# A new order of steps in a normalization, and of the split of weights into high and low parts, in a two-block transformer kernel

**Profiler page.** The page is one execution under the profiler, slowest core; times in us unless marked ns, Lnnn a source line. Parts: engine busy times, 40 slices in busy tenths (PEclk is TensorE's granted clock), DMA queues, the critical chain, the costliest instruction groups (busy, mean ns, idle before and its releaser), DMA issues. The chain is left out here.

```text
span 1320.5 us, 21948 instructions
## 1 busy us (share of the span) xinstructions
PE 1292.3 (98%) x7792; PEld 1162.6 (88%) x7792; DVE 861.7 (65%) x1576; ACT 685.9 (52%) x1361; POOL 489.6 (37%) x571
## 2 busy tenths in 40 slices
PE   8999999999999999999999999999999999999998
PEld 7999877989999988888999898889889989888887
DVE  4666765799999833364556677557987777533454
ACT  4666744545555522245666777535455555322352
POOL 5555582256556300036766667410122332000000
PEclk9999999999999999999999999999999999999999
DMA  6222213333333332223211332222323232422221
GB/s 182 73 73 71 74 65 96 96 119 105 100 123 95 110 113 95 86 52 95 68 53 49 74 80 81 96 99 85 107 80 111 81 111 64 173 90 91 76 97 64
DMA packets 120640, 120.65 MB, mean 91 GB/s; under 512 B 22732, under 2 KB 107419, under 8 KB 120562
## 3 DMA queue, kind: packets, MB, share of 16 engines
q1 hardware_dynamic: 118464, 112.92, 27.4%
q0 software_dynamic: 2096, 6.71, 1.6%
q10 hardware_dynamic: 2, 0.00, 0.0%
HBM read 117.52 MB, written 2.10 MB: 91 GB/s over the span
## 5 line engine op out<-in xcount | busy, mean ns | idle before, releaser
L2322 PE MATMUL ps<-h_hi,w_hi 128*128 128x256 f32 (+1 forms) x752 | 239.1, 318 | 0.4 <-ACT ps L1561 0.4
L2324 PE MATMUL ps<-h_hi,w_lo 128*128 128x256 f32 (+1 forms) x752 | 238.5, 317 | 0.0
L2323 PE MATMUL ps<-h_lo,w_hi 128*128 128x256 f32 (+1 forms) x752 | 238.3, 317 | 0.0
L1697 DVE TENSOR_TENSOR w_lo<-w_raw,w_hi 128x512 fp32r<-128x512 f32 x164 | 106.3, 696 | 148.9 <-ACT w_hi L1198 148.8
L1198 ACT ACTIVATE w_hi<-w_raw 128x512 fp32r<-128x512 f32 x164 | 92.5, 620 | 181.7 <-PE ps L2545 158.1
L2541 PE MATMUL ps<-w_hi,st_hi 128*128 128x512 f32 x432 | 171.2, 396 | 0.0
L2545 PE MATMUL ps<-w_hi,st_lo 128*128 128x512 f32 x432 | 170.5, 395 | 0.0
L2543 PE MATMUL ps<-w_lo,st_hi 128*128 128x512 f32 x432 | 170.4, 394 | 0.0
L2408 PE MATMUL ps<-w_hi,h_hi 128*128 128x384 f32 (+2 forms) x528 | 168.4, 329 | 0.4 <-DVE h_lo L1740 0.2
L2410 PE MATMUL ps<-w_hi,h_lo 128*128 128x384 f32 (+2 forms) x528 | 163.5, 320 | 0.0
L2324 PEld LDWEIGHTS ps<-h_hi,w_lo 128*128 128x128 f32 x752 | 142.9, 190 | 9.6
(11 more groups left out here) (267 smaller groups left out, 2968.1 us busy)
## 6 DMA issues: line engine op xcount, KB each, us to landing
w_raw<-in_w_up_dram SPq DMA_DIRECT2D x25, 1024.0 KB, 5.3
w_raw<-in_w_down_dram SPq DMA_DIRECT2D x22, 1024.0 KB, 4.9
w_raw<-in_w_in_dram SPq DMA_DIRECT2D x72, 256.0 KB, 3.5
w_raw<-in_w_gate_dram SPq DMA_DIRECT2D x11, 1024.0 KB, 5.2
w_raw<-in_w_out_dram SPq DMA_DIRECT2D x8, 1024.0 KB, 5.0
w_raw<-in_w_up_dram SPq DMA_DIRECT2D x16, 512.0 KB, 3.6
w_raw<-in_w_in_dram SPq DMA_DIRECT2D x32, 128.0 KB, 2.9
w_raw<-in_w_ple_gate_dram SPq DMA_DIRECT2D x4, 1024.0 KB, 5.0
```

Of the source, the lines that this page charges most:

```text
L1697: dve.tensor_tensor(w_lo[:, slot, q], w_raw[:, slot, q], w_hi[:, slot, q].bitcast(F32), ALU.subtract).then_inc(lo_done, 1)
L2322: pe.matmul(out_, s_hi, m_hi, start=first and n == 0, stop=False, skip_group_check=True)
L2323: pe.matmul(out_, s_hi, m_lo, start=False, stop=False, skip_group_check=True)
L2324: mm = pe.matmul(out_, s_lo, m_hi, start=False, stop=last and n == len(pairs) - 1, skip_group_check=True)
```

**Starting point.**

| | before |
|---|---|
| time, median of 3 | 1322.21 us (1321.73 to 1323.26) |
| profiled execution: time | 1322.21 us |
| profiled execution: span | 1320.5 us |
| TensorE (PE) busy | 1292.3 us, 98% |
| VectorE (DVE) busy | 861.7 us, 65% |
| ScalarE (ACT) busy | 685.9 us, 52% |
| GpSimd (POOL) busy | 489.6 us, 37% |
| granted TensorE clock | 1.000 |

**Computes.**

```python
def second_block(x, p, ln_mix, w_in, ...):
    h = x
    hn = rms_norm_2(h, ln_mix[i])
    z = hn @ w_in[i]
    (q1, q2, k1, k2, va, qf, kf, vf, fg, qc, kc, vc) = jnp.split(z, IN_SPLITS, axis=-1)
    ...   # q and k are normed per head
    o_a = diff_attention(q1, q2, k1, k2, va, lam, subln_gain[i], lam_init)     # probs(q1,k1) - lam * probs(q2,k2)
    o_b = forgetting_attention(qf, kf, vf, log_f)
    o_c = chunk_attention(qc, kc, vc, rel_bias[i])
    h = h + jnp.concatenate([o_a, o_b, o_c], axis=-1) @ w_out[i]
    h = h + conv_gated_mlp(rms_norm_2(h, ln_ffn[i]), ...)
    gate = jax.nn.sigmoid(rms_norm_2(h, ln_ple[i]) @ w_ple_gate[i])
    h = h + (p[i] @ w_ple_proj[i]) * gate
```

**Patch.** Three things. (1) `norm_steps`: the normalization b = 4, which interleaved `post`, `pre` and `turned`, now does `turned` 0 and 1 first, then `post` 2 and 3, `pre` 2 and 3, `hook` 1, and `turned` 2 and 3; b = 2 gets a third hook, between `pre` 2 and `pre` 3, and on VectorE the low part of the second half-load is cut in two: its first piece stays within `post` 3, its second goes to the new hook. (2) In the second mixer, from half-load 12 on, the second `split_lo` and the `split_rest` come one slot later, and so do the `split_rest` of half-load 2 and of the first output weights. (3) In the first mixer, `PV` of map 7 comes five slots after its last scores in place of seven.

```diff
--- before.py
+++ after.py
@@ -86,12 +86,10 @@
     if b == 0:
         return [("pre", 0), ("pre", 1), ("hook", 0), ("turned", 0), ("pre", 2), ("turned", 1), ("pre", 3), ("turned", 2),
                 ("turned", 3)]
-    first = [("post", 0), ("post", 1), ("pre", 0), ("pre", 1), ("hook", 0)]
-    if b == 4:
-        return first + [("post", 2), ("turned", 0), ("post", 3), ("pre", 2), ("turned", 1), ("pre", 3), ("turned", 2),
-                        ("hook", 1), ("turned", 3)]
-    return first + [("turned", 0), ("turned", 1), ("post", 2), ("post", 3), ("hook", 1), ("pre", 2), ("pre", 3),
-                    ("turned", 2), ("turned", 3)]
+    late = {2: [("hook", 1), ("pre", 2), ("hook", 2), ("pre", 3)], 4: [("pre", 2), ("pre", 3), ("hook", 1)]}\
+        .get(b, [("hook", 1), ("pre", 2), ("pre", 3)])
+    return [("post", 0), ("post", 1), ("pre", 0), ("pre", 1), ("hook", 0), ("turned", 0), ("turned", 1), ("post", 2),
+            ("post", 3)] + late + [("turned", 2), ("turned", 3)]
 
 
 def columns(chunk):
@@ -162,10 +160,10 @@
 
     def low_parts(load, n, shared):
 
-        for i, later in enumerate((0, 0) if shared else (0, 1, 2, 2)):
+        for i, later in enumerate((0, 1, 2, 2)[:2 if shared else 4]):
             slots.add(n + later, ("split_lo", load, i))
         if shared:
-            slots.add(n + 1, ("split_rest", load, 1))
+            slots.add(n + 2, ("split_rest", load, 1))
 
     for k, chunk in enumerate(chunks):
         first[k] = n
@@ -177,7 +175,7 @@
                 slots.add(n - 2, ("split", 2, i))
             for i in range(2):
                 slots.add(n - 2, ("split_lo", 2, i))
-            slots.add(n - 2, ("split_rest", 2, 1))
+            slots.add(n - 1, ("split_rest", 2, 1))
             continue
         for half in range(1 if chunk[0] == "pool" else 2):
             loads += 1
@@ -232,7 +230,7 @@
             slots.add(at + 1, ("N", m, t))
             slots.add(at + 4, ("T", m, t), ("E", m, t))
             if t == 0:
-                slots.add(at + (6 if diff_maps or m == units[-1][0] else 7 if m == units[-1][0] - 4 else 5), ("PV", m))
+                slots.add(at + (6 if diff_maps or m == units[-1][0] else 5), ("PV", m))
         else:
             slots.add(at + 1, ("exp", m, t))
         if m < diff_maps and m % 2:
@@ -252,7 +250,7 @@
         else:
             slots.add(end + 1 + j, ("split_rest", loads + 1, j))
     if diff_maps:
-        slots.add(end, ("split_rest", loads + 1, 1))
+        slots.add(end + 1, ("split_rest", loads + 1, 1))
     for i, n in enumerate(outs):
         slots.add(end + n, ("out", i // 2, i % 2))
     steps = slots.in_order()
@@ -1743,11 +1741,11 @@
                     elif kind == "hook":
                         hooks[t]()
 
-            def projection_lo(mx, n):
+            def projection_lo(mx, n, pieces=(0, 1)):
 
                 def hook():
                     c = mx.c0 + n
-                    for piece in range(2):
+                    for piece in pieces:
                         dve.wait_ge(hi_done, 4 * c + 2 * (piece + 1))
                         q = load_piece(mx, n, piece, 2)
                         dve.tensor_tensor(w_lo[:, c % 2, q], w_raw[:, c % 2, q], w_hi[:, c % 2, q].bitcast(F32),
@@ -2284,7 +2282,8 @@
             block_swiglu(N_ROWS)
             dve.wait_ge(hid_done, MT)
             row_products(hid, N_DOWN, C_DOWN1, G_DOWN1, N_ROWS)
-            norm(2, True, G_MIX2 - T, [projection_lo(mixers[1], 0), lambda: None], projection_lo(mixers[1], 1))
+            norm(2, True, G_MIX2 - T, [projection_lo(mixers[1], 0), lambda: None, projection_lo(mixers[1], 1, (1,))],
+                 projection_lo(mixers[1], 1, (0,)))
             mixer(mixers[1])
             dve.wait_ge(shared_read, n2.n["shared"])
             dve.wait_ge(lo_done, 4 * (C_OUT2 + 2))
```

**After the run.** New time over old: 1.0066, so slower.

The changed kernel takes 1330.34 us (median of four, 1329.88 to 1335.01), the kernel before 1322.34 us beside it: 8.0 us slower, a ratio of 1.0066 with a 95% interval of 1.0053 to 1.0079. The time lies outside the predicted range, 5.1 us above its upper end. Fifteen executions of the changed kernel are on record, all within these bounds: in six the mean granted clock is 1.000, with a median of 1330.2 us, and in nine 0.999 or 0.998.

The account below looks back on a forecast made before the run. The prediction took TensorE to bound the whole run, busy for 1292.3 of 1320.5 us. Its terms, 1.7 - 1.2 - 0.2, gave about 0.3 us slower: 1322.6 us, with a range of 1319.8 to 1325.2.

Parts of the forecast that it names:

- The bound: Whole run: TensorE bounds it, busy 1292.3 of 1320.5 us; the change can only give or take its idle time.
- The last normalization: Before the gate: low parts of tiles 0 and 1 delay tile 2's addition; TensorE waits about 1.7 us, paid in full.
- The differential chunks: Second mixer: low part one slot later no longer delays the ring, nor becomes a new wait; about 1.2 us back.
- the forecast's sum: All terms together: 1.7 - 1.2 - 0.2, about 0.3 us slower.
- The second block's first normalization: Gets tile 2 earlier, but TensorE idles there only before tiles 0 and 1: at most 0.2 us gained.
- The value product: Map 7's earlier value product only changes places with a short wait: zero, give or take 0.8 us.
- The counter-case: 740-830 us: some 5 us of waits go, last normalization loses under 1; about 1318.5 us; over 0.2% faster: 0.13.

Follow-up runs that it names:

- the kernel with that wait alone: Only the cut low part of half-load 1 in the second block's first normalization, on the kernel before: 1323.13 us, ratio 1.0006.

**Why the prediction was wrong.**

The cause of the 8.0 us is that the change breaks the timing between VectorE and TensorE at five places: at four VectorE now delivers an operand later than TensorE wants it, at the fifth TensorE has lost the work that it did while VectorE finished one. TensorE, busy for 98% of the run before, does not make it up later: the changed kernel is 7.8 us late behind the second mixer and still 7.8 us late at the last normalization. Each part alone on the kernel before cost: the new order of the last normalization 2.3 us, the later low parts in the differential chunks and of the output weights 2.15 us, the later second half of half-load 2 (four row blocks of projection weights) 1.3 us, the cut low part in the second block's first normalization 0.8 us (an interval that reaches zero), the earlier value product of attention map 7 1.4 us. That is 7.9 us together, and without the value product the change cost 6.7 us.

- **The bound** was read rightly: but for the clock (below), time was lost as idle time of TensorE. It was also read too narrowly. The forecast counted the idle time that could be won and moved it about; what could be lost is not limited by the idle time there was.
- **The last normalization, forecast at 1.7 us slower, cost 2.3 us.** The chain from the delayed addition over the root and the scaling to the transposes of tile 2 was right in kind: they waited 1.4 us. What was left out is the second step of the same new order. The 2.49 us in which VectorE makes low parts of the next weights moved ahead of the low part of tile 2, and TensorE waited 0.8 us more at the product of that tile.
- **The differential chunks, forecast at 1.2 us faster, cost 2.15 us: the step that failed**, and 3.35 of the 7.7 us between the forecast's sum and the result. The forecast took the low part of a half-load for what holds up the ring (the turned queries and keys), and held that one slot later it would still be in time, being wanted only two slots later.
  - The gain was misread. In the kernel before one such low part ended at 807.55 us, and the ring work at 811.34 began after VectorE had stood idle for 0.82 us, waiting for ScalarE's share of the ring. With the low parts alone moved, the ring waits between 735 and 860 us fell from 1.9 to 0.2 us in the list, but VectorE's ring work and TensorE's product with it started 0.85 and 0.92 us later than before, in an execution that was already 0.85 us late: TensorE came late to the ring because it had just stood 0.83 us for the low part.
  - The low part was not in time: at five half-loads TensorE waited for it, 3.6 us in all. Slots are an order, not a time. Before, TensorE began on that half-load's low quarters at 809.42, 1.9 us after the low part was ready; that, and the time of the two quarters that GpSimd makes, was the whole slack. One slot later the low part stands behind two ring instructions of 1.5 us together and the other VectorE work of that slot, and ended at 811.45, when TensorE, which had begun on the low quarters at 810.28, already stood still.
  - The output weights were left out. The same lines move their low parts; TensorE waited 0.9 us for them, and 1.3 of the 2.4 us by which that execution ends up late arise there.
- **Half-load 2, not in the sum at all, cost 1.3 us.** It is the same kind of delay, of a larger piece: the wait was 1.6 us.
- **The second block's first normalization, forecast at up to 0.2 us faster, cost 0.8 us.** The forecast put TensorE's idle time there before token tiles 0 and 1; in the trace of the kernel before 1.0 us of it lay before tile 2, at 595.7 us, and that wait did go. But it went because TensorE already stood for 1.9 us at the projection just ahead, waiting for the second piece of the low part, which the change had moved behind the scaling of tile 2 (1.76 us). The forecast asked what the move frees and not who waits for the moved piece.
- **The value product, forecast at zero give or take 0.8 us, cost 1.4 us, of which the waits show 0.6 and the starts of the same instructions 0.85.** The rest stays open. The late slot was a filler: TensorE worked there while VectorE finished the rows that the next transposes need.
- **The counter-case** of the forecast, 1318.5 us, was a faster kernel, in which VectorE removes ring and low-part waits. The slower side had no mechanism of its own, and so the range ended 5.1 us short.

A further effect is the clock. In the profiled execution of the changed kernel the granted clock between 598 and 602 us was 0.59, right after 1.9 us of idle TensorE:

```profile
594.00:598.00 4.00, 2.07 (x12) 1.75 (x11) 3.77 (x4) 1.15 (x2) 2.52 (x5) 0.98 0.01 2
598.00:602.00 4.00, 4.00 (x17) 3.90 (x18) 1.65 (x2) 1.03 (x1) 3.26 (x8) 0.59 0.76 216
```

That is (0.02 + 0.41) x 4 = 1.7 us not granted, in this execution; the kernel without the value product's move had the same wait and a full clock. It explains why some executions are longer, not the 8.0 us: the six executions of the changed kernel with a full clock have a median of 1330.2 us, 7.9 us above the kernel before. The Trainium skill, "TensorE: Matmul & The Clock Gate", section "What's actually happening", says that an activity monitor gates the clock by how busy TensorE has lately been, and that it runs freely, without regard to when a kernel starts. The traces fit this: the same wait at the same place was followed by 0.59 in the changed kernel's execution and by 1.00 in that of the kernel without the value product's move.

How the new waits are found is what the Trainium skill, "Perfetto Trace Analysis", section "Optimization Strategy", describes: look for the gaps of the contended engine, determine which semaphore it waits for and who updates it, and make that dependency start sooner. Here each new gap led to a VectorE instruction, and all but one of these (the rows ahead of the first mixer's transposes) the change itself had moved to a later place.

**What to carry to other kernels.**

Where one engine is busy for 98%, a step moved to a later slot on another engine must be priced by its consumer: take from the trace the end of the producer and the start of its first use, and compare that slack (1.9 us here) with everything that the new order puts in between (a 1.5 us pair, plus what holds up that engine). Price every step that a reordering delays, not only the one that it is meant to free, since the losses at several places add up (6.5 us in parts, 6.7 together). A wait that leaves the list is a gain only if the instruction behind it starts sooner: here ring waits of 1.9 us shrank to 0.2 us and the ring's products started no sooner. Whether moving a step helps can be seen in advance from what the engine waits for right ahead of the work that is to be freed: here it was ScalarE and not the moved step. And an odd-looking late slot on the busy engine can be a filler for a dependency next to it; look at what stands right behind it before taking it away.

**What the runs showed of the hardware.**

That TensorE's clock can fall in a kernel that keeps it busy for 97% was not expected: after 1.9 us of idle time the granted clock was 0.59 of full speed over the next 4 us in one execution, and in eleven executions of the kernel with that wait alone, four had a mean clock of 0.999 and took about 2 us longer (1324.9 against 1322.8 us, medians). The waits of 1.4 and 1.6 us at other places were not followed by it in the profiled executions. The wait of 1.9 us is not needed for it: one of 33 executions of the kernel before, which lacks that wait, had a mean clock of 0.997 and took 1325.17 us (median 1322.36), and so had one of the eleven with the last normalization's new order alone (1327.01 us, median 1324.68).
